# State-space recurrence over chunks of four tokens, in one stage with the other mixer's twelve projections

**Profile.** How to read it: one execution, slowest core, us unless ns; L and a number is a source line. 1 busy time by engine, 2 the same in 40 slices (tenths; PEclk the granted TensorE clock), 3 DMA queues, 4 the chain that set the end, 5 groups by cost and what they waited for, 6 DMA issues and landing times. The chain is left out here.

```text
span 5045.6 us, 60012 instructions
## 1 busy us (share of the span) xinstructions
PE 4224.3 (84%) x22492; PEld 3805.3 (75%) x22492; DVE 3120.1 (62%) x5760; ACT 1627.4 (32%) x2982; POOL 1559.2 (31%) x938
## 2 busy tenths in 40 slices
PE   3245876799999979999877868879999996999996
PEld 3135665799989969999767547679998896999996
DVE  3895153258888857777622270234788886767763
ACT  1021110123357743333210141102335775333331
POOL 2143001345544422222124012134554443222213
PEclk7577966899999989999978877789999998999998
DMA  1001101135578989999511113113556888999961
GB/s 71 0 0 45 33 17 52 56 129 179 180 254 327 339 306 304 308 302 305 181 60 50 34 56 117 40 56 117 173 182 226 328 326 310 310 308 306 302 212 66
DMA packets 399961, 879.04 MB, mean 174 GB/s; under 512 B 25383, under 2 KB 208487, under 8 KB 394824
## 3 DMA queue, kind: packets, MB, share of 16 engines
q1 hardware_dynamic: 321352, 590.18, 34.1%
q0 software_dynamic: 78336, 285.25, 16.4%
HBM read 745.68 MB, written 129.65 MB: 173 GB/s over the span
## 5 line engine op out<-in xcount | busy, mean ns | idle before, releaser
L187 PE MATMUL p0e_y_ps<-p0e_w,p0e_v_parts 128*128 128x448 f32 x3072 | 639.3, 370 | 35.0 <-DVE p0e_v_parts L170 35.0
L187 PE MATMUL p1e_y_ps<-p1e_w,p1e_v_parts 128*128 128x448 f32 x3072 | 638.9, 369 | 35.5 <-DVE p1e_v_parts L170 35.5
L187 PEld LDWEIGHTS p0e_y_ps<-p0e_w,p0e_v_parts 128*128 128x128 f32 x3072 | 579.8, 189 | 94.2 <-DVE p0e_v_parts L170 35.5
L187 PEld LDWEIGHTS p1e_y_ps<-p1e_w,p1e_v_parts 128*128 128x128 f32 x3072 | 579.5, 189 | 94.7 <-DVE p1e_v_parts L170 36.0
L187 PE MATMUL p1s_s_ps<-p_xn,p1s_u_parts 128*128 128x448 f32 x1728 | 350.9, 364 | 0.0
L187 PE MATMUL p0s_s_ps<-p_xn,p0s_u_parts 128*128 128x448 f32 x1728 | 350.9, 364 | 0.0
L187 PEld LDWEIGHTS p1s_s_ps<-p_xn,p1s_u_parts 128*128 128x128 f32 x1728 | 323.5, 187 | 25.3
L187 PEld LDWEIGHTS p0s_s_ps<-p_xn,p0s_u_parts 128*128 128x128 f32 x1728 | 323.5, 187 | 25.3
L1797 POOL DMA_INDIRECT p0e_fetched<-peer_v_dram,p_row_v x128 | 149.1, 1165 | 504.9 <-DVE p0e_total L1835 474.4
L1797 POOL DMA_INDIRECT p1e_fetched<-peer_v_dram,p_row_v x128 | 148.7, 1161 | 505.4 <-DVE p1e_total L1835 474.9
L187 PE MATMUL p1g_s_ps<-p_xn,p1g_u_parts 128*128 128x448 f32 x1344 | 293.8, 375 | 10.1 <-DVE p1g_u_parts L170 10.1
(11 more groups left out here) (549 smaller groups left out, 8765.4 us busy)
## 6 DMA issues: line engine op xcount, KB each, us to landing
p0e_vt<-peer_v_dram SPq DMA_DIRECT2D x64, 1024.0 KB, 6.5
p1e_vt<-peer_v_dram SPq DMA_DIRECT2D x64, 1024.0 KB, 6.7
p0s_ut<-peer_ut_dram SPq DMA_DIRECT2D x72, 512.0 KB, 3.6
p1s_ut<-peer_ut_dram SPq DMA_DIRECT2D x72, 512.0 KB, 3.4
p0g_ut<-peer_ut_dram SPq DMA_DIRECT2D x56, 512.0 KB, 12.4
gates<-p0g_grid SPq DMA_DIRECT2D x14, 2048.0 KB, 7.6
p0e_acts<-activities SPq DMA_DIRECT2D x32, 896.0 KB, 10.2
p0e_gt<-gates SPq DMA_DIRECT2D x32, 896.0 KB, 12.9
```

The costliest lines, as they stand in the source:

```text
L187: last = pe.matmul(out(a), weights(wp).bitcast(F32R), moving(xp, a).bitcast(F32R), start=start and m == 0, stop=stop and m == len(PRODUCTS ...
```

**Timings so far.**

| | us |
|---|---|
| median of the three runs | 5036.1 |
| the profiled execution | 5047.4 |
| its span, first to last instruction | 5045.6 |
| busy in the span: TensorE / its weight loads | 4224.3 / 3805.3 |
| busy: VectorE / ScalarE / GpSimd | 3120.1 / 1627.4 / 1559.2 |
| first instruction of `hgrn` | 607.8 |

**Reference program.**

```python
def s5_mixer(u, h0_re, h0_im, a_re, a_im, log_dt, b_re, b_im, c_re, c_im, d, glu_w, glu_b):
    ...
    mag = jnp.exp(a_re * dt)
    lb_re = mag * jnp.cos(a_im * dt)
    lb_im = mag * jnp.sin(a_im * dt)
    ...
    x_re = jnp.einsum('gpc,btgc->btgp', bb_re, uf)
    x_im = jnp.einsum('gpc,btgc->btgp', bb_im, uf)
    ...
    cum_re, cum_im, s_re, s_im = lax.associative_scan(_cplx_combine, (ar, ai, x_re, x_im), axis=1)
    h_re = s_re + cum_re * h0r - cum_im * h0i
    h_im = s_im + cum_re * h0i + cum_im * h0r
    y = (jnp.einsum('gcp,btgp->btgc', c_re, h_re) - jnp.einsum('gcp,btgp->btgc', c_im, h_im)
         + d.reshape(A_GROUPS, A_GROUP) * uf)
    y = jax.nn.gelu(y.reshape(Bn, T, A_WIDTH))
    out = y * jax.nn.sigmoid(y @ glu_w + glu_b)
    return out, h_re[:, -1], h_im[:, -1]
```

**Modification.** The recurrence is taken over chunks of four tokens (STEP = 4): 144 chunks instead of 576 tokens. Within a chunk the effect of u on y is a 128 x 128 block-Toeplitz matrix `toep` for a tile of 32 channels (four steps by 32 channels), the chunk's contribution to the state is a matrix `ebt`, and the state before the chunk reaches the four outputs through `ff`. The state itself is scanned with |lambda| to the fourth and a rotation table of 128 chunks. The matrices are built for each pair of tiles by VectorE (`make_maps`: products of C and B with the powers of lambda), TensorE (transposes and the kernel's products) and ScalarE (copies). D stands in the kernel's diagonal.

Order: the parameters and powers are computed in `init` (`S5Setup`), the tables by VectorE at the end of its list in `inu` (`S5Tables.on_vector`), where ScalarE evacuates each product in sixteen pieces that place step s of each chunk on partitions 32 s and following, and the weight buffers are two. The stage `mx` (`s5_and_projections`) holds the recurrence of eight pairs and the twelve projections, interleaved by hand: three half projections for each pair. There ScalarE makes the weights' high parts and applies the GELU in the read-out's evacuation, GpSimd the rest, VectorE the maps and the scans. The stages `seg`, `s5b`, `s5p`, `s5s` and `hgm` are gone; `xn` is kept for all projections, the masks are loaded and made during `inv`, and the gate's loads are issued at the start of its own stage. B and C come from DRAM as 128 x 2 x 16 x 32.

```diff
+    def __init__(self, nc, name, w_dram, n_in, n_out, bufs=4):
+        self.K = bufs
...
+                if beside:
+                    beside(dve)
...
-def s5(nc, dr, cst, u, cat):
...
+class S5Setup:
...
+        for n in range(1, STEP):
+            cur, pre = self.pow[:, :, :, n], self.pow[:, :, :, n - 1]
...
+class S5Tables:
...
+        for j in range(4):
+            rows = res[j * S5_CH:(j + 1) * S5_CH].rearrange("p a (c s) -> p a c s", s=STEP)
+            for s in range(STEP):
+                last = act.activation(halves(self.u[s * S5_CH:(s + 1) * S5_CH, 4 * q + j, :], CHUNKS),
+                                      rows[:, :, :, s], ACT.Copy)
...
+        while k < CP:
+            tiles = min(S5_TILES, self.LIMIT // k)
...
+def s5_and_projections(nc, dr, cst, tables, xn, w_dram, qfg, y):
...
+                for n in range(NOUT):
+                    if n >= WR:
+                        sp.wait_ge(w_split, n - WR + 1)
+                    sp.dma_start(w[:, n % WR, :], w_dram[n]).then_inc(w_landed[n % WR], 16)
...
+                for n in range(NOUT):
+                    pool.wait_ge(w_high, n + 1)
+                    leave_rest(pool, w_parts[:, n % SR, REST, :], w[:, n % WR, :], w_parts[:, n % SR, HIGH, :])\
...
+                def make_kernel(p):
+                    pe.wait_ge(ebt_ready, p + 1)
+                    for j in range(2):
                         for r in range(2):
...
+                            pe.matmul(kern[:, j, :], bb[:, r, 2 * p + j, :],
+                                      ff[:, p % 3, r, j, 0:STEP, :].rearrange("p s n -> p (s n)"),
+                                      start=(r == 0), stop=False, skip_group_check=True)
+                        last = pe.matmul(kern[:, j, 0:S5_CH], cst["ident"][0:S5_CH, 0:S5_CH], tables.dd[:, 2 * p + j, :],
+                                         start=False, stop=True, skip_group_check=True)
...
+                def read_in(p):
+                    pe.wait_ge(ebt_ready, p + 1)
+                    if p:
+                        pe.wait_ge(x_used, p)
                     for r in range(2):
...
+                        for j in range(2):
+                            last = pe.matmul(x_ps[:, r, j * CHUNKS:(j + 1) * CHUNKS], ebt[:, p % 2, r, j, :],
+                                             u[:, 2 * p + j, :], start=True, stop=True, skip_group_check=True)
+                    last.then_inc(x_ready, 1)
+                def read_out(p):
+                    pe.wait_ge(h_ready, p + 1)
+                    pe.wait_ge(toep_ready, p + 1)
+                    if p:
+                        pe.wait_ge(gelued, p)
+                    for j in range(2):
+                        cols = slice(j * CHUNKS, (j + 1) * CHUNKS)
+                        for r in range(2):
+                            pe.matmul(y_ps[:, cols], ff[:, p % 3, r, j, 1:STEP + 1, :].rearrange("p s n -> p (s n)"),
+                                      hh[:, p % 2, r, cols], start=(r == 0), stop=False)
+                        last = pe.matmul(y_ps[:, cols], toep[:, p % 2, j, :], u[:, 2 * p + j, :], start=False, stop=True)
+                    last.then_inc(y_ready, 1)
...
+                turn_maps(0)
+                make_kernel(0)
+                for p in range(NP2):
+                    read_in(p)
+                    if p:
+                        read_out(p - 1)
+                    project(3 * p)
+                    if p + 1 < NP2:
+                        turn_maps(p + 1)
+                    project(3 * p + 1)
+                    if p + 1 < NP2:
+                        make_kernel(p + 1)
+                    project(3 * p + 2)
+                read_out(NP2 - 1)
...
+                def keep_product(n):
+                    act.wait_ge(multiplied, n + 1)
+                    act.activation(halves(qfg[:, n, :]), acc[:, n % 2, :, 0:HALF], ACT.Copy).then_inc(evacuated, 1)
+                    high(n + 2)
...
+                        for s in range(STEP):
+                            last = act.activation(steps[:, :, s], y_ps[s * S5_CH:(s + 1) * S5_CH, j * CHUNKS:(j + 1) * CHUNKS],
+                                                  ACT.Gelu_apprx_tanh)
...
+                for p in range(NP2):
+                    if p:
+                        keep_output(p - 1)
+                    if p % 2 == 1:
+                        keep_product(3 * p // 2)
+                    if p + 1 < NP2:
+                        keep_maps(p + 1)
+                    if p % 2 == 0:
+                        keep_product(3 * p // 2)
+                    if p + 1 < NP2:
+                        keep_kernel(p + 1)
+                    if p % 2 == 1:
+                        keep_product(3 * p // 2 + 1)
...
+                def make_maps(p):
+                    if p >= 2:
+                        dve.wait_ge(turned, p - 1)
+                    if p >= 3:
+                        dve.wait_ge(y_ready, p - 2)
...
+                    dve.tensor_tensor(f[0][:, :, 1:, :], cr, lr, ALU.mult)
+                    dve.tensor_tensor(t2, ci, li, ALU.mult)
+                    dve.tensor_tensor(f[1][:, :, 1:, :], ci, lr, ALU.mult)
+                    dve.tensor_tensor(t3, cr, li, ALU.mult)
...
+                def scan(p):
+                    dve.wait_ge(x_ready, p + 1)
...
+                    dve.tensor_tensor(gr, xr, c1, ALU.mult)
+                    dve.tensor_tensor(ta, xi, s1, ALU.mult)
+                    dve.tensor_tensor(gi, xi, c1, ALU.mult)
+                    dve.tensor_tensor(tb, xr, s1, ALU.mult).then_inc(x_used, 1)
+                    dve.drain()
...
+                    for r in range(2):
+                        dve.tensor_tensor_scan(g[:, r, :], a, g[:, r, :], 0.0, ALU.mult, ALU.add)
...
+                for p in range(NP2):
+                    scan(p)
+                    if p + 2 < NP2:
+                        make_maps(p + 2)
...
+def s5_gate(nc, dr, cst, yg, cat):
...
+                    yg = cat[:, 4:8, :]
...
+                        with Linear(nc, "inu", dr["w_in_u"], DC, 4, bufs=2) as lin:
+                            norm(0, 0, xn, None, lin.start)
+                            tables = S5Tables(setup, right)
+                            tables.open(lin.st)
+                            lin.run(xn, "act", tables.keep_input, beside=lambda dve: tables.on_vector(dve, cst["ident"]))
+                        s5_and_projections(nc, dr, cst, tables, xn, dr["w_in_qfg"], qfg, yg)
+                        tables_at.close()
+                        s5_gate(nc, dr, cst, yg, cat)
...
+                        linear_by_token(nc, "inv", dr["w_in_i"], BH * P, xn, v, CH, NCH + 1, load_masks, make_masks)
```

More of the change, by code:

```diff
@@ L485, in _ @@
                     sp.dma_start(w[:, c, :], w_dram[:, c, :]).then_inc(w_landed[c], 16)
+                if loads:
+                    loads(sp)
+            if beside:
+                @block.gpsimd
+                def _(pool):
+                    beside(pool)
             @block.vector
@@ new lines, in make_maps, with by_tile @@
+                    dve.tensor_tensor(t3, br, li, ALU.mult)
+                    for r in range(2):
+                        dve.tensor_copy(e[r][:, :, STEP - 1, :], bb[:, r, two, :])
+                    dve.drain()
+                    dve.tensor_tensor(e[0][:, :, 0:STEP - 1, :], e[0][:, :, 0:STEP - 1, :], t2, ALU.subtract)
+                    dve.tensor_tensor(e[1][:, :, 0:STEP - 1, :], e[1][:, :, 0:STEP - 1, :], t3, ALU.add)
+                    dve.drain().then_inc(maps_ready, 1)
+                def by_tile(ap):
+                    return ap.rearrange("p (j c) -> p j c", j=2)
@@ L595, in _ @@
+                    dve.memset(by_start[:, :, :, 0:1], 0.0)
+                    for r in range(2):
+                        dve.tensor_copy(by_start[:, r, :, CP:CHUNKS:2], z.h0[:, r, two, :])
                     dve.drain()
-                    dve.tensor_scalar(ang[:], ang[:], 3.1415925, -3.1415925, ALU.min, ALU.max)
-                    dve.tensor_tensor(den[:], are, are, ALU.mult)
-                    dve.tensor_tensor(tmp[:], aim, aim, ALU.mult)
+                    a = tables.decay[:, two, :].rearrange("p j c -> p (j c)")
@@ L641, in _ @@
-                @block.tensor
-                def _(pe):
-                    for q in range(4):
-                        pe.wait_ge(bb_ready, q + 1)
-                        if q >= 2:
-                            pe.wait_ge(copied, 2 * (q - 1))
-                        for r in range(2):
-                            for j in range(4):
-                                last = pe.transpose(tr[:, q % 2, r, j, :], bb[:, r, j, :], cst["ident"])
-                            last.then_inc(turned, 1)
@@ new lines, in _, with gate @@
+                dve.drain()
+                dve.tensor_tensor(ends[:], ends[:], x_end[:], ALU.add).then_inc(ends_ready, 1)
+def s5_gate(nc, dr, cst, yg, cat):
+    y = cat[:, 0:4, :]
+    with Linear(nc, "glu", dr["w_glu"], 4, 4) as lin:
+        def gate(eng, o, res):
```

(7 more changed lines are left out.)

749 lines of the change are left out of this document (389 added, 360 removed).

**After the run.** The edit saved 5.8% of the run time.

The kernel after takes 4737.6 us (median; 4729.1 to 4750.8) where the kernel before, timed on the same chip, takes 5036.4 us (5020.6 to 5043.1): a ratio of 0.9425 with the interval 0.9401 to 0.9449. The forecast of 4752.3 us lies 14.7 us above the median, and 4737.6 lies inside the range of 4728 to 4806. The profiled execution took 4750.8 us, its span 4748.6.

A forecast was written before the change was run, and what follows sets the result against it. VectorE (some 336 us) and TensorE (88 us) bound the front one after the other; terms -349.5 + 4 + 24 + 40 - 3 + 0.7 = -283.8 us, from median 5036.1 to 4752.3 us; range 4728 to 4806.

The forecast's parts named there:

- The path: Front of the program: each stage ends with a barrier, so one us saved in a stage ends the kernel one us earlier.
- Start-up: Parameter load and chain before the norm: +4 us, the norm starting at about 16.1 instead of 12.15.
- Normalisation: Stage between start-up and input projection: no change, 0 us.
- Input projection: Stage with the tables built behind its weight casts: +24 us, 56.8 instead of 32.9.
- Merged stage: Recurrence of eight pairs beside the twelve projections: +40 us, 128.2 instead of 88.2.
- wait on maps: Merged stage: VectorE's lag of 1.8 us a pair makes TensorE wait from the fourth pair, about 5 us in all.
- The loss to GpSimd: Merged stage: VectorE loses 0.61 us per us of GpSimd's splits, 2.8 us a pair.
- the loop: Merged stage, TensorE's work on pairs and projections: 108 us, 13.5 a pair.
- The formula of the Trainium skill: VectorE in the merged stage: fixed latency, (N + 151) / 0.96 ns; would end the sum some 14 us later; not used.
- (a): Rival, merged stage: VectorE sets the pace at 18 to 20 us a pair, stage 143 to 155 us; chance 0.14.
- (b): Rival, merged stage: recurrence not beside the projections, stage 260 us, 132 more than forecast, kernel 4884; chance 0.07.
- (c): Rival, merged stage: ScalarE's small pieces at 5 us each make the kernel slower, about 5150 us; chance 0.01.

**Why the prediction was right, and where it was not.**

**The path.** The claim that each stage's barrier passes on what is saved in it held to 3 us at `hgrn`'s start, and nothing behind it ate the gain. The prediction had named any change behind the value projection as a sign of being wrong. There is one, 9.8 us between the two first profiles; one stage of it differs in all profiles by 6 us, and its cause isn't known.

**Start-up** came to +2.9 for +4: the chain ended at 13.5, not 14.7. The parameters were used at 2.5 instead of 3.2, and the chain behind them took 11.0 us for 11.5 by my sum, so the 5 us that I took for the powers, inside 3 to 10, were near. **Normalisation** was taken as unchanged and is 2.1 us shorter; ScalarE's first table load is no longer in it (one load of 1283 ns in this stretch of after, two in that of before), which would explain 1.3 of it, but that was not tried; TensorE's sum over the channels took 10.2 us for 11.0.

**Input projection** 56.3 for 56.8: the tables start at 72.59, 22.3 us into the stage for 22.6 by my sum, and take 34.0 with the barrier for 34.2. Here a wait that I had priced as given was the largest gain left: four buffers take 13.3 us out of the stage.

**Merged stage** 130.3 for 128.2, and that it is so near is in part luck, because errors cancel. The start, up to the first product, took 13.1 us for 10.6; TensorE's own work from there to its last product 109.8 for 106.4; its wait on maps 1.1 for 5; the end with the barrier 6.3 for 6.3. That is +2.5, +3.4 and -3.9.

VectorE's own work is 11.9 us a pair for 12.5. The loss to GpSimd is 3.1 for 2.8, by another law. From the earlier trace rows I had read a proportional slowdown, but the row bears the other reading as well, since GpSimd's operation ends 1.35 us after VectorE's begins, and 1.98 is that plus 0.63. The 0.61 itself was the loss of 1.21 us over VectorE's 1.98; over GpSimd's 1.76, which the text says, it is 0.69, and the 4.5 us of that sum would have given 3.1. The splits were 2.5 us each, 3.7 a pair, and not 4.5; each holds VectorE for 2.05. The law says what to do: move the work, not shorten it. TensorE took 14.1 for 13.5 a pair: the parts of my own list sum to 13.8 (4.2 and three half products of 3.2), the mean over the loop hid that, and a half product takes 3.3. The recorded sum also has slips of its own: seven times the 1.8 us of kernel and transposes is 12.6, not 10.1, and the loop, 108 us in one sentence, enters as 106.4. So VectorE lags 0.9 us a pair, not 1.8, and TensorE's wait on maps comes at the seventh pair with 1.1 us, not from the fourth with 5. The start is longer because the last step of the first map is held by GpSimd's first split (at 110.96, 2.53 us for 0.35), which my sum of the start left out. With GpSimd out of the way the first read-in comes 9.0 us into the stage instead of 11.2.

The formula of the Trainium skill for short operations ("VectorE: DVE Perf Modes", the section on the TRN2 errata), cited in the prediction, was rightly left out of the sum for the maps: 256 columns take 0.42 us, as it gives, but follow each other at 0.34 here too (and the 0.69 that the prediction has for 512 columns is 0.68 in the earlier trace rows). VectorE's alone is 11.9 us a pair, below even the 12.5 of the sum without it.

**The rivals.** (a) VectorE at 18 to 20 us a pair didn't come about, and its price was too low: the run with doubled splits has a mean pair of 18.2 us and took 155.5, where the sum (10.6 + 6 x 18.2 + 24) gives 144; the one with more VectorE work has 17.5 and took 153.0, for 140. (b) Serial: the kernel that was made so costs 52 us more, not the 132 that I had worked out. I had a pair at 21.5 us, and it takes 11.9: 3.4 of the 15.3 for VectorE were GpSimd's holds and too much own work, and ScalarE's and TensorE's hand-overs, which I had added, are hidden by maps made two pairs ahead (VectorE waits for nothing there). (c) ScalarE's pieces take 0.43 and 0.29 us, a tenth of what it needed; ScalarE is busy 62.7 of 130.3 us, just under the half that was to be the sign.

**The total.** 14.7 us off in the median, with 3.0 of it in the front. The rest, 12 us, lies behind the value projection, where the forecast had no term: two stages that come out at one of two lengths whatever the kernel, 12 us apart, and the gather of the second retrieval, 6 us shorter, are of that size, but no run assigns the sum. The measured time is inside the range, near its lower end.

**What to carry to other kernels.**

When two serial stages are merged, write down each engine's period a unit, its company included, and look at which is longer by how much: here 15.0 against 14.1, hidden by maps made two units ahead, and any further VectorE work then showed in full. GpSimd is no free helper beside VectorE: a 2.4 us operation there took about 2.05 us of VectorE, and doing the same work on VectorE cost 1.14. Read the front and the rest of a long program separately: the length of the changed stage told a gain of 5 us, and the start of the next unchanged part one of 18, that the times of whole runs could not.

**What the hardware showed that I had not expected.**

- GpSimd's operation on SBUF holds a VectorE operation that reads SBUF alone to its own end, whatever its size: 2.15 us for a copy of 16 columns that takes 0.16, 2.53 for 0.42; those with one input in PSUM go on at 0.45.
- The same 864 TensorE instructions were busy 116.9 us with the gaps filled (granted clock 0.93) and 144.4 us with them open (0.64 in the stretch with gaps): with the engine's gaps filled, the work that was there went faster too.
- A stage of 3080 matmuls takes about 656 or about 668 us at the same granted clock of 0.98, by TensorE's pace (298 or 292 products in 60 us); it occurs twice in an execution, and all four combinations of the two lengths occur in the twelve traces.
